# Three buffers in place of two for cached value pages, and a new order of turns around them

**Trace summary.** One profiled execution on the slowest core, in us unless ns is written; L12 is line 12 of the kernel. 1 busy time (PEld: TensorE's weight loads), 2 busy tenths in 40 slices (PEclk: granted clock), 3 DMA queues, 4 the chain that ended last, 5 costly groups with the idle time before them and its releaser, 6 DMA issues.

```text
span 2696.2 us, 40311 instructions
## 1 busy us (share of the span) xinstructions
PE 2325.0 (86%) x15834; PEld 2004.2 (74%) x15834; DVE 1275.7 (47%) x2039; ACT 1019.1 (38%) x1538; POOL 309.4 (11%) x322
## 2 busy tenths in 40 slices
PE   6979868888989699999888797689798896999996
PEld 5739746566768699989785496556676686999895
DVE  3387842232225666662345877413213346666523
ACT  3213334335433355552232233244344334555521
POOL 0003312232200000000000142123221000000000
PEclk9989978898989899999999798888889998999998
DMA  4362361122234122222314524511222431222221
GB/s 152 99 214 86 124 197 54 48 81 66 66 103 149 47 87 95 95 88 80 107 55 137 171 92 144 170 48 59 75 70 59 136 125 41 95 88 94 87 87 55
DMA packets 113696, 264.59 MB, mean 98 GB/s; under 512 B 14739, under 2 KB 49075, under 8 KB 112611
## 3 DMA queue, kind: packets, MB, share of 16 engines
q1 hardware_dynamic: 107138, 252.96, 29.6%
q10 hardware_dynamic: 6368, 9.05, 1.0%
HBM read 234.21 MB, written 27.76 MB: 97 GB/s over the span
## 4 chain that ended last, share of the span: by engine, by line
PE 62%; DVE 14%; ACT 7%; SPq 5%; issue 4%; DMA 4%; POOL 3%; ACTq 0%; DVEq 0%; POOLq 0%
PE PS L522 37%; PE PS L609 8%; PE PS L994 3%; SPq L414 3%; DVE TM L1588 2%; DVE M L1587 2%; PE PS L949 2%; DVE S L1404 2%; SPq L473 2%; PE PS L852 2%; POOL WL L1824 1%; ACT WH L1037 1%; DVE F L1401 1%; POOL F L1818 1%; PE PS L905 1%
## 5 line engine op out<-in xcount | busy, mean ns | idle before, releaser
L522 PE MATMUL PS<-XH,WH 128*128 128x260 f32 x2592 | 537.5, 289 | 50.6 <-DVE XL L1401 35.2
L522 PE MATMUL PS<-XL,WH 128*128 128x260 f32 x2592 | 527.8, 285 | 5.5 <-issue 5.5
L522 PE MATMUL PS<-XH,WL 128*128 128x260 f32 x2592 | 526.0, 284 | 0.0
L1037 ACT ACTIVATE WH<-R 128x1024 fp32r<-128x1024 f32 x270 | 286.0, 1059 | 622.1 <-PE PS L522 549.8
L522 PEld LDWEIGHTS PS<-XH,WH 128*128 128x128 f32 x2592 | 406.3, 191 | 59.2 <-issue 47.7
L1425 DVE TENSOR_TENSOR WL<-R,WH 128x1024 fp32r<-128x1024 f32 x172 | 210.9, 1226 | 422.1 <-ACT WH L1037 421.4
L522 PEld LDWEIGHTS PS<-XL,WH 128*128 128x128 f32 x2592 | 405.3, 191 | 5.9 <-issue 5.9
L522 PEld LDWEIGHTS PS<-XH,WL 128*128 128x128 f32 x2592 | 403.8, 191 | 0.0
L609 PE MATMUL PS<-XH,WH 128*128 128x260 f32 x1024 | 314.7, 307 | 22.0 <-ACT RB L1055 17.8
L1824 POOL TENSOR_TENSOR WL<-R,WH 128x1024 fp32r<-128x1024 f32 x98 | 232.7, 2374 | 638.5 <-ACT WH L1037 637.6
L609 PE MATMUL PS<-XL,WH 128*128 128x260 f32 x1024 | 301.7, 295 | 0.0
(11 more groups left out here) (318 smaller groups left out, 3043.3 us busy)
## 6 DMA issues: line engine op xcount, KB each, us to landing
R<-w_up SPq DMA_DIRECT2D x88, 512.0 KB, 3.3
R<-k_c SPq DMA_DIRECT2D x128, 256.0 KB, 2.9
R<-w_gate SPq DMA_DIRECT2D x64, 512.0 KB, 3.8
R<-w_proj SPq DMA_DIRECT2D x58, 512.0 KB, 3.3
R<-w_down SPq DMA_DIRECT2D x44, 512.0 KB, 3.3
GATES<-RB SPq DMA_DIRECT2D x128, 130.0 KB, 3.9
S<-GATES SPq DMA_DIRECT2D x64, 260.0 KB, 2.7
S<-v_c SPq DMA_DIRECT2D x64, 192.0 KB, 2.6
```

The costliest lines, as they stand in the source:

```text
L522: i = mm(PS[:, bank + a, 0:HALF], p[:, w, k * 128:(k + 1) * 128], x[:, a * HALF:(a + 1) * HALF], start=first and p is WH and x is hi, stop ...
L1037: do(A(WH[:, half(l, m), :], slot(l, SPLIT[m]), ACT.Copy), w_hi)
```

**Old kernel.**

- median of 3 runs: 2695.93 us (2694.45 to 2698.84)
- the profiled execution: 2697.95 us, span 2696.2 us
- mean granted TensorE clock of the profiled execution: 0.918 of full speed
- PE busy with matmuls: 2325.0 us, 86% of the span
- DVE, ACT, POOL busy: 1275.7, 1019.1, 309.4 us
- value pages, issue to landing of one DMA (median, 192 KB): 2.6 us
- stage of the turns in the first layer: about 329 to 430 us from the span's start

**Task.**

```python
def token_mix(xn, pos, w, st):                      # st: the cache; None for the prompt
    (a_q, a_k, a_v, ..., d_xbc, d_dt, gate) = jnp.split(xn @ w['w_in'], offs, axis=-1)
    # A: top-k keys by an indexer; softmax over the selected ones, then the sum over values
    o_a = ...   # a sample reads its 8 pages of keys and its 8 pages of values
    # B: stick-breaking weights a over all cached and new positions
    vb_all = jnp.concatenate([gather_past(st['b_v'], pt).astype(vb.dtype), vb], axis=1)
    o = jnp.einsum('bhtl,blhd->bthd', a, v.astype(f32))
    # C and D: a recurrent state per sample is read and updated by one step
    hc, c1, n1, m1 = mlstm_scan(qc, kc, vc, ig, lf, c0, n0, m0)
    xbc, conv_new = causal_dwconv(d_xbc, conv_buf, w['d_conv_w'], w['d_conv_b'])
    yd, h1 = ssd_scan(dx, dt, a_neg, dbm, dcm, h0)
    g = jax.nn.sigmoid(gate.reshape(bsz, t, N_BRANCH, D_MODEL))
    merged = (g[:, :, 0] * (o_a @ w['w_br_a']) + g[:, :, 1] * (o_b @ w['w_br_b'])
              + g[:, :, 2] * (o_c @ w['w_br_c']) + g[:, :, 3] * (o_d @ w['w_br_d']))
    return merged @ w['w_out'], ...
```

**Change tried.** A third buffer for quads is laid over `TM` from `T_CK` on (the token-major tiles CK, CK+1 and CV). The quads go to the first seven turns, 0, 1, 2, `qk`, `vx`, `cb` and `gates`, where before they went to the seven turns that transpose the tiles 0 to 6 of `TO_TM`. So the copies of turns 3 and later into `TM` follow the last quad. The gate filling is spread anew: seven steps in each of the first seven turns and then four, where it was five in every turn; it ends at step 112 as before. A buffer is refilled once the quad three places earlier has been used.

```diff
-IN_TURN = [PAST_P + 5 * (i + 1) for i in range(len(TURNS))]
+IN_TURN = [PAST_P + 7 * (i + 1) if i < 7 else PAST_P + 49 + 4 * (i - 6) - (i == 14) for i in range(len(TURNS))]
...
-QUADS_AT = [PAST_P, PAST_P] + [IN_TURN[TURNS.index(i)] for i in range(7) for _ in range(2)]
-LOAD_QUADS = [[k for k in range(NQ) if (QUADS_AT[k - 2] // STEPS + RING - 1 if k >= 2 else 1) == q] for q in range(NG)]
+NBUF = 3
+QUADS_AT = [PAST_P, PAST_P] + [IN_TURN[n] for n in range(7) for _ in range(2)]
+LOAD_QUADS = [[k for k in range(NQ) if (QUADS_AT[k - NBUF] // STEPS + RING - 1 if k >= NBUF else 1) == q]
+              for q in range(NG)]
+QUAD_NO = [sum(c % NBUF == k % NBUF for c in range(k + 1)) for k in range(NQ)]
+QUADS_OF = [sum(c % NBUF == i for c in range(NQ)) for i in range(NBUF)]
...
-                            TM[:, T_XX:T_XX + 4, :, :].rearrange("p a t d -> p (a t d)"))]
+                            TM[:, T_XX:T_XX + 3, :, :].rearrange("p a t d -> p (a t d)"),
+                            TM[:, T_CK:T_CK + 3, :, :].rearrange("p a t d -> p (a t d)"))]
...
-                    elif k >= 2:
-                        sp.wait_ge(*quad_used.nth(l, k - 2))
+                    elif k >= NBUF:
+                        sp.wait_ge(*quad_used.nth(l, k - NBUF))
...
-                pe.wait_ge(quad_full[k % 2].sem, 64 * (NQ // 2 * l + k // 2 + 1))
+                pe.wait_ge(quad_full[k % NBUF].sem, 64 * (QUADS_OF[k % NBUF] * l + QUAD_NO[k]))
...
-                    if what in range(7):
-                        cached_values(l, 2 * what + 2)
-                        cached_values(l, 2 * what + 3)
+                    if n < 7:
+                        cached_values(l, 2 * n + 2)
+                        cached_values(l, 2 * n + 3)
```

More of the change, by code:

```diff
@@ L227, in trunk_kernel @@
         tile_used = sig("tile_used", NPROJ + NU + 40 + 8 + 44 + 22)
-        quad_full = [sig(f"value_pages{i}_loaded", 0) for i in range(2)]
+        quad_full = [sig(f"value_pages{i}_loaded", 0) for i in range(NBUF)]
         quad_used = sig("value_pages_used", NQ)
@@ L469, in cached_values @@
                         sp.wait_ge(*sb_a.nth(l, 0))
-                    elif k >= 2:
-                        sp.wait_ge(*quad_used.nth(l, k - 2))
+                    elif k >= NBUF:
+                        sp.wait_ge(*quad_used.nth(l, k - NBUF))
                     for g in range(4):
-                        sp.dma_start(QUAD[k % 2][:, g, :],
+                        sp.dma_start(QUAD[k % NBUF][:, g, :],
                                      v_c[l, bass.ds(page(sp, PAGES * (4 * s + g) + j), 1)].rearrange("o p c -> (o p) c")
-                                     ).then_inc(quad_full[k % 2].sem, 16)
+                                     ).then_inc(quad_full[k % NBUF].sem, 16)
                 for q in range(NG):
@@ L575, in cached_values @@
                 s, j = divmod(k, PAGES)
-                pe.wait_ge(quad_full[k % 2].sem, 64 * (NQ // 2 * l + k // 2 + 1))
+                pe.wait_ge(quad_full[k % NBUF].sem, 64 * (QUADS_OF[k % NBUF] * l + QUAD_NO[k]))
                 for g in range(4):
-                    ins = mm(PS[32 * g:32 * g + 8, 2 * s, 0:V_REC], PA[:, PAGES * j + 4 * s + g, :], QUAD[k % 2][:, g, :],
+                    ins = mm(PS[32 * g:32 * g + 8, 2 * s, 0:V_REC], PA[:, PAGES * j + 4 * s + g, :], QUAD[k % NBUF][:, g, :],
                              start=False, stop=j == PAGES - 1, skip_group_check=True)
```

**Predicted.** PE's 61.0 us page waits capped the saving, but the samples' chain behind turn 7 would end the floor copies at 432.4 instead of 429.89: about 2.5 us lost a layer, 5 in two, giving 2701 us, between 2685 and 2712.

**After the run.** New time over old: 1.0052, so slower.

The changed kernel takes 2711.08 us, the median of 14 runs (2701.94 to 2725.20). The kernel before takes 2695.95 us beside it (14 runs). The ratio is 1.0052, with a 95% interval of 1.0033 to 1.0071: slower by some 14 us (the two medians lie 15.1 us apart). The profiled execution has a span of 2712.4 us and a mean granted clock of 0.917.

The account below looks back on a forecast made before the run.

Parts of the forecast that it names:

- a third buffer doesn't quicken the pages: Value-page quads: SyncE issues back to back, one per 4.40 us, so another buffer only removes idle time between quads.
- where the delay comes from: ACT, first layer: all 14 quads precede turn 7, so its copy starts near 393.5 instead of 375.20, 18 us later.
- two terms behind that copy: After turn 7's copy: 33.6 us to the state update's end, then copy-out 2.2 us, broadcast and floor copies about 3.
- The way from it to the end of the state update: From turn 7's copy, mostly DVE's own work: 33.6 us as in the trace before, ending at 427.
- The other term: Behind the state update: samples' copy-out 2.2 us, broadcast and two floor copies about 3, ending at 432.4, formerly 429.89.
- the forecast 2.5: Each layer's loss, about 2.5 us: PE waits for the samples' output instead of the quads; the two lose 5 us.
- The forecast's other side: Pages landed, rows return and quads issue a few us sooner; turn 7's chain ends near 424, time 2690 us; faster 0.23.

**Why the prediction was right in its direction and too small in its size.**

The prediction was 2701 us, 5 us slower, 2.5 in each layer; measured were 14 us, nearly three times that. The 2711.08 us lie just inside the stated range of 2685 to 2712, thanks to its width and not to the sum. The stage, from the first product of value pages to the end of ACT's two floor copies (L1251 before, in front of the prompt's branches C and D), got 6.1 us longer in the first layer and 7.0 in the second.

**Main cause.** All 16 quads of value pages, where it was eight, now lie ahead of the point where ACT, which has written the samples' rows to DRAM, fetches them back (behind the `gates` turn and the copy of the turn after it, turn 7), and these rows start the update of the samples' states on DVE. That update, with the copy-out of the samples behind it, now ends the stage. Before, DVE stood waiting for PE for 8.60 us there; after, PE stands waiting for DVE's copy-out (9.59 us in the first layer and 11.8 in the second). With the last six steps of the update (the writes of the new states) left out the changed kernel falls from 1.0052 to 0.9986 of the time before, and the kernel before, with the same steps left out, doesn't fall (1.0015). With the rows alone written and fetched earlier, the stage falls by 9.3 us over both layers in the one profiled execution, and the ratio to 1.0038, whose interval overlaps that of the changed kernel.

**Right: a third buffer doesn't quicken the pages.** SyncE issues a quad every 4.4 us at best in both kernels, and PE still waits 48.3 us for pages, of 61.0. The buffer gives a head start of one quad: with two buffers in the new order the stage was 8.9 us longer over both layers, about one quad's issue in each. The prediction gave the buffer no price of its own.

**Right: where the delay comes from and, in the first layer, how long it is.** The copy of turn 7 was to start 18.3 us later. Measured from the stage's first product it starts 65.6 us in, where it was 46.9: 18.6 us later. In the second layer it starts 20.8 us later, 2.5 more than forecast.

**Wrong: two terms behind that copy.** The way from it to the end of the state update was taken at 33.6 us, as before; it took 35.3. In the first layer ACT could not fetch the rows at once: it had written them only at 393.37, behind the gate work of the turn ahead, and the last of these writes took 4.58 us, so the fetch came 2.6 us after the start of the copy and not 1.0. The rows were then back sooner (DVE started 4.1 us after the fetch instead of 6.4), but DVE's own work took 28.5 us instead of 26.2, as it met two of GpSimd's long subtractions where it had met one. The other term is the copy-out, the broadcast and the floor copies. Taken at 5.2 us, they took 6.95 (431.89 to 438.84), because the four broadcast products took 3.75 us instead of 1.98, at a granted clock of 0.50 instead of 1.00. In the first layer that clock had fallen in an earlier wait of PE, 5.29 us for ACT's gate copies, and had not risen since; in the second it fell in the wait of 11.8 us for the copy-out. In the first layer the misses are 0.3 us for the copy, 1.6 for the update and 1.75 behind it, 3.7 above the forecast 2.5 and so near the 6.1 measured; in the second they are 2.5, 0.3 and 1.75, which with the 2.5 make the 7.0 measured.

**Not in the prediction: what the new spread of the gate filling saves.** The prediction gave the filling no term of its own. The runs take order and filling apart: three buffers and the new order with the old filling cost 30.8 us in the two stages; the new filling takes back 17.7 of them, since the last gate steps, and ACT's sigmoids behind them, are then done before the wait. Alone, on the kernel before, the new filling changes the time by nothing that can be measured (ratio 0.9994) and makes the two stages 4.1 us shorter.

The forecast's other side, 2690 us with pages and rows coming sooner, did not occur: the fetch of the rows started 68.2 us after the stage's first product, where it was 48.0.

**What to carry to other kernels.**

Work that is put ahead of a long chain on other engines delays the end of that chain, and so the stage, unless the chain has slack. So find the first link of the chain (here the samples' rows leaving ACT) and its slack before deciding an order by PE's waits for loads alone. Where the issuing engine already works back to back, as SyncE did here, one buffer more gave a head start of one load and no faster pace. And when a change moves PE's waits, price the work behind them at the clock that such waits leave (0.50 here, in both layers), not at the clock that the same lines had before.

**What the runs showed of the hardware.**

Two steps of DVE took about as much longer as a step of GpSimd lasted that ran beside them. In the changed kernel one multiply-add to 128x1 took 2.42 us where its twin before the change had taken 0.22, and one of 128x1024 took 3.40 where the others took 1.28. The timelines of GpSimd

```profile
416.91 2.37 POOL L1829 TENSOR_TENSOR WL<-R,WH 128x1024 fp32r<-128x1024 f32 x1 [21.09 <-ACT WH L1042]
425.89 2.34 POOL L1829 TENSOR_TENSOR WL<-R,WH 128x1024 fp32r<-128x1024 f32 x1 [6.60 <-ACT WH L1042]
```

and of DVE

```profile
416.88 2.42 DVE L1409 SCALAR_TENSOR_TENSOR SC<-SC 128x1 f32<-128x1 f32 x1
...
425.91 3.40 DVE L1409 SCALAR_TENSOR_TENSOR HS<-HS,SC,S 128x1024 f32<-128x1024 f32 x1
```

show why it looks like a block and not like sharing: the first DVE step ends at 419.30 and GpSimd's at 419.28, and the second ends 3.40 us after its start, 1.08 us after GpSimd's end at 428.23, near its own 1.28. The Trainium skill, "SBUF — State Buffer", section "Who interferes with whom", says that a DVE instruction with two SBUF inputs contends with a GpSimd instruction that reads SBUF, and that the port pair which they share is locked exclusively; the trace agrees, with these two pairs. The two starts lie within 0.03 us of each other both times, so which came first can't be read from them. No run took the subtraction off GpSimd to test it.

The granted clock of the changed kernel, from the view of stretches (busy time of PE, PE's weight loads, DVE, ACT and POOL; then the clock, the DMA share and GB/s):

```profile
412.00:414.00 2.00, 0.00 (x0) 0.00 (x0) 1.79 (x7) 0.00 (x0) 0.00 (x0) 1.00 0.00 0
416.00:424.00 8.00, 8.00 (x38) 7.88 (x38) 7.40 (x18) 4.04 (x7) 2.37 (x1) 0.50 0.06 19
424.00:434.00 10.00, 0.41 (x2) 0.26 (x2) 9.52 (x15) 6.56 (x8) 2.34 (x1) 0.50 0.29 79
434.00:440.00 6.00, 6.00 (x7) 2.04 (x8) 1.08 (x2) 1.88 (x3) 0.00 (x0) 0.50 0.03 3
```

The clock fell in PE's wait of 5.29 us that ended at 415.73. It stayed at 0.50, the 1.2 GHz level, through the 8 us after it, in which PE was busy all the time, and through the next 10, in which it was busy for 0.41; so the four products behind the wait for the copy-out ran at it too. Why it did not rise in the 8 us of work is not shown. The same four products before the change, and the stretch that they begin in:

```profile
421.77 1.98 PE L789 MATMUL PS<-F,K 4*128 4x512 f32 x4
421.00:424.00 3.00, 3.00 (x13) 1.67 (x12) 0.11 (x1) 2.02 (x3) 0.46 (x1) 1.00 0.38 72
```

The Trainium skill, "TensorE: Matmul & The Clock Gate", Part 1, gives 1.2 GHz as the clock of an idle array; the trace agrees, with the clock at 1.00 early in the wait of 5.29 us and at 0.50 behind it, and with 3.75 us for four products that took 1.98 at 1.00.
